# Expert rows scaled by their gate and added by the scatter into output rows that hold the residual

## What was changed

`y_rows` is gone. As soon as a tile of the residual is ready, SyncE stores it to the output tensor. The gates are split in three bf16 parts and brought to the order of the blocks by sixteen one-hot matmuls, into `gate_of` (row by block). ScalarE's copy of an expert block scales each row by its gate. The scatter addresses the output tensor's token rows and adds (`compute_op=ALU.add`). The combining stage is removed. Some small router tables move to where `h2` lies, so VectorE waits for the residual's stores before it writes them; the table has two parts instead of three.

```diff
@@ SyncE
+            out_t = out[0].rearrange("(t p) d -> t p d", p=P)
+            for t in range(T):
+                sp.wait_ge(c_h2, 2 * t + 4)
+                sp.dma_start(out_t[t], h2[:, t, :]).then_inc(h_stored, 16)
...
             wait_alone(sp, y_stored, last_b * 16 + 16)
-            sp.wait_ge(unit_used, last_b * UNITS + (UNITS + 2))
-            y_t = y_rows.rearrange("(t c p) d -> p t c d", p=P, c=TOP)
-            for i in range(4):
-                sp.dma_start(y_tiles[:, i, :, :], y_t[:, i, :, :]).then_inc(s_y[i], 16)
-            for i in range(4):
-                sp.wait_ge(s_y[i], 48)
-                sp.dma_start(y_tiles[:, 4 + i, :, :], y_t[:, 4 + i, :, :]).then_inc(s_y[i], 16)
-            out_t = out[0].rearrange("(t p) d -> t p d", p=P)
-            for t in range(T):
-                sp.wait_ge(f_out, t + 1)
-                sp.dma_start(out_t[t], h2[:, t, :]).then_inc(out_stored, 16)
-            sp.wait_ge(out_stored, 16 * T)
@@ TensorE
-                    last = pe.matmul(psum[:, 2, 0:3 * NB], pos_hot[:, c, t, :],
+                    last = pe.matmul(psum[:, 2, 0:2 * NB], pos_hot[:, c, t, :],
...
+            def gate_rows():
+                pe.wait_ge(r_gates, 1)
+                n = 0
+                for t in range(T):
+                    for c in range(TOP):
+                        last = pe.matmul(psum[:, 7, 0:3 * NB], pos_hot[:, c, t, :],
+                                         blk_gates[:, c, t, :, :].rearrange("p a b -> p (a b)"),
+                                         start=(n == 0), stop=(n == TOP * T - 1))
+                        n += 1
+                last.then_inc(r_gate_rows, 1)
...
             pe.sem_inc(unit_used, 2)
+            gate_rows()
             gather_tp(1)
@@ ScalarE
-                act.copy(y_sb, banks(2, 2)).then_inc(y_act, 1)
+                gate = gate_of[:, 0:1] if first else gate_of[:, bass.ds(b, 1)]
+                act.activation(y_sb, banks(2, 2), ACT.Copy, scale=gate).then_inc(y_act, 1)
@@ VectorE
+            dve.wait_ge(h_stored, 16 * T)
             for c in range(TOP):
...
-                step(dve.tensor_scalar(blk_vals[:, c, :, 2, :], blk_hot[:, c, :, :], float(c), None, ALU.mult))
...
-            step(dve.scalar_tensor_tensor(row_f[:, 1, :], told[:, 1, :], float(P), row_f[:, 0, :], ALU.mult, ALU.add))
-            step(dve.scalar_tensor_tensor(row_f[:, 1, :], told[:, 2, :], float(P), row_f[:, 1, :], ALU.mult, ALU.add))
...
+            def split_gates():
+                step(dve.tensor_copy(gate_bits[:, 0, :, :], gates[:, :, :]))
+                step(dve.tensor_tensor(gate_rest[:, :, :], gates[:, :, :], gate_bits[:, 0, :, :], ALU.subtract))
+                step(dve.tensor_copy(gate_bits[:, 1, :, :], gate_rest[:, :, :]))
+                step(dve.tensor_tensor(gate_bits[:, 2, :, :], gate_rest[:, :, :], gate_bits[:, 1, :, :], ALU.subtract))
+                for c in range(TOP):
+                    for n in range(3):
+                        last = dve.tensor_tensor(blk_gates[:, c, :, n, :], blk_hot[:, c, :, :],
+                                                 over(gate_bits[:, n, :, c], 1, NB), ALU.mult)
+                last.then_inc(r_gates, 1)
...
-            for t in range(T):
-                dve.wait_ge(s_y[t % 4], 16 * (t // 4 + 3))
-                dve.scalar_tensor_tensor(h2[:, t, :], y_tiles[:, t, 0, :], gates[:, t, 0:1], h2[:, t, :], ALU.mult,
-                                         ALU.add).then_inc(f_part, 1)
-                dve.wait_ge(f_part, t + 1)
-                dve.scalar_tensor_tensor(h2[:, t, :], y_tiles[:, t, 1, :], gates[:, t, 1:2], h2[:, t, :], ALU.mult,
-                                         ALU.add).then_inc(f_out, 1)
@@ GpSimd
-                pool.indirect_dma_start(out=y_rows, out_offset=bass.IndirectOffsetOnAxis(ap=row_col[:, 0:1], axis=0),
-                                        in_=y_sb, in_offset=None, bounds_check=TOP * S - 1,
-                                        oob_is_err=False).then_inc(y_stored, 16)
+                pool.indirect_dma_start(out=out[0], out_offset=bass.IndirectOffsetOnAxis(ap=row_col[:, 0:1], axis=0),
+                                        in_=y_sb, in_offset=None, bounds_check=S - 1, oob_is_err=False,
+                                        compute_op=ALU.add).then_inc(y_stored, 16)
```

More of the change, by code:

```diff
@@ L97, in hybrid_block @@
     f_rows = nc.dram_tensor("f_rows", [S, D], F32).ap()
-    y_rows = nc.dram_tensor("y_rows", [TOP * S, D], F32).ap()
     with ExitStack() as ctx:
@@ L178, in hybrid_block @@
         hid = part(46592, DE)
-        pos_hot = part(41984, TOP, T, P, dt=BF16)
-        blk_vals = part(43008, TOP, T, 3 * NB, dt=BF16).rearrange("p c t (a b) -> p c t a b", a=3)
-        blk_hot = part(44160, TOP, T, NB)
+        pos_hot = part(32768, TOP, T, P, dt=BF16)
+        blk_vals = part(33792, TOP, T, 2 * NB, dt=BF16).rearrange("p c t (a b) -> p c t a b", a=2)
+        blk_hot = part(34560, TOP, T, NB)
+        blk_gates = part(35328, TOP, T, 3 * NB, dt=BF16).rearrange("p c t (a b) -> p c t a b", a=3)
         hot = part(47104, TOP, T, NE)
@@ L186, in hybrid_block @@
         e_all = part(48128, T, NG, EG)
-        row_f = part(48384, 2, NB)
+        row_f = part(48384, NB)
         logits = part(48480, T, NR)
-        y_tiles = part(0, T, TOP, D)
         ident = sb("ident", [P, P])
@@ L256, in hybrid_block @@
         empty = sb("empty", [P, NB])
-        row_i = sb("row_i", [P, 2, NB], I32)
+        row_i = sb("row_i", [P, NB], I32)
+        gate_rest = sb("gate_rest", [P, T, TOP])
+        gate_bits = sb("gate_bits", [P, 3, T, TOP], BF16)
+        gate_of = sb("gate_of", [P, NB])
         tok_col = sb("tok_col", [P, 1], I32)
@@ L325, in hybrid_block @@
         y_act = sem("y_act"); y_stored = sem("y_stored")
-        s_y = s_x
-        f_part = sem("f_part"); f_out = sem("f_out"); out_stored = sem("out_stored")
+        h_stored = sem("h_stored")
+        r_gates = sem("r_gates"); r_gate_rows = sem("r_gate_rows"); r_gate_of = sem("r_gate_of")
         class Plan:
@@ L1204, in _ @@
             high_unit(3, 3, 4)
+            act.wait_ge(r_gate_of, 1)
             pass_of(0, first=True)
@@ L1634, in _ @@
             dve.wait_ge(r_rows, 1)
-            told = psum[:, 2, 0:3 * NB].rearrange("p (a b) -> p a b", a=3)
+            told = psum[:, 2, 0:2 * NB].rearrange("p (a b) -> p a b", a=2)
             step(dve.tensor_scalar(empty[:, :], told[:, 0, :], 0.0, 65536.0, ALU.is_equal, ALU.mult))
             step(dve.scalar_tensor_tensor(empty[:, :], told[:, 0, :], 1.0, empty[:, :], ALU.subtract, ALU.add))
-            step(dve.scalar_tensor_tensor(row_f[:, 0, :], told[:, 1, :], float(P), empty[:, :], ALU.mult, ALU.add))
-            step(dve.scalar_tensor_tensor(row_f[:, 1, :], told[:, 1, :], float(P), row_f[:, 0, :], ALU.mult, ALU.add))
-            step(dve.scalar_tensor_tensor(row_f[:, 1, :], told[:, 2, :], float(P), row_f[:, 1, :], ALU.mult, ALU.add))
-            step(dve.tensor_copy(row_i[:, :, :], row_f[:, :, :]), r_table)
+            step(dve.scalar_tensor_tensor(row_f[:, :], told[:, 1, :], float(P), empty[:, :], ALU.mult, ALU.add))
+            step(dve.tensor_copy(row_i[:, :], row_f[:, :]), r_table)
             def low_xT(b):
@@ L1681, in _, with gather_gates @@
             step(dve.tensor_tensor(fresh_i[:, 2:NB], be_f[:, 2:NB], be_f[:, 1:NB - 1], ALU.not_equal), r_idx)
+            def split_gates():
[8 more added lines that the diff above has]
+                last.then_inc(r_gates, 1)
+            def gather_gates():
+                dve.wait_ge(r_gate_rows, 1)
+                told = psum[:, 7, 0:3 * NB].rearrange("p (a b) -> p a b", a=3)
+                step(dve.tensor_copy(gate_of[:, :], told[:, 0, :]))
+                step(dve.tensor_tensor(gate_of[:, :], told[:, 1, :], gate_of[:, :], ALU.add))
+                step(dve.tensor_tensor(gate_of[:, :], told[:, 2, :], gate_of[:, :], ALU.add), r_gate_of)
+            split_gates()
             last_b = dve.value_load(last_i[0:1, 0:1], min_val=NE - 1, max_val=NB - 2)
@@ L1690, in _ @@
             hidden(0)
+            gather_gates()
             low_unit(1, UNITS + 1)
@@ L1852, in tokens_of @@
                     wait_alone(pool, xg_landed, b * 16)
-                pool.tensor_copy(tok_col[:, :], row_i[:, 0, bass.ds(b, 1)]).then_inc(tok_ready, 1)
+                pool.tensor_copy(tok_col[:, :], row_i[:, bass.ds(b, 1)]).then_inc(tok_ready, 1)
             def gather(b):
@@ L1865, in rows_of @@
                     wait_alone(pool, y_stored, b * 16)
-                pool.tensor_copy(row_col[:, :], row_i[:, 1, bass.ds(b, 1)]).then_inc(row_ready, 1)
+                pool.tensor_copy(row_col[:, :], row_i[:, bass.ds(b, 1)]).then_inc(row_ready, 1)
             def scatter(b):
@@ L1890, in _ @@
             rows_of(0, first=True)
+            pool.wait_ge(h_stored, 16 * T)
             scatter(0)
```

## The computation

```python
def hierarchical_moe(f, ...):
    ...
    top_p, top_i = lax.top_k(e_prob, TOP_K_INNER)
    gate = (g_w[:, None] * top_p).reshape(-1)
    ...
    def expert_block(args):                      # 128 rows of one expert
        toks, gts, e = args
        xb = xt[toks]
        hid = jax.nn.silu(xb @ w_gate[e]) * (xb @ w_up[e])
        y = hid @ w_down[e]
        return y * gts[:, None].astype(y.dtype)
    ...
    out = jnp.zeros((n_tok, d), y.dtype).at[row_tok].add(y)

h = h + hybrid_mixer(rmsnorm(h), ...)
f = rmsnorm(h, ffn_norm[l])
h = h + hierarchical_moe(f, ...)
```

## Baseline

| | before |
|---|---|
| median of 3 runs | 1507.49 us (1498.18 to 1508.5) |
| the profiled execution | 1500.1 us, span 1498.3 us |
| PE busy | 1309.0 us, 87% |
| DVE busy | 977.3 us, 65% |
| ACT busy | 845.8 us, 56% |
| POOL busy | 443.5 us, 30% |
| DMA moved | 271.96 MB, mean 182 GB/s |
| q1, the weights and all plain DMAs | 74860 packets, 250.24 MB, 44.7% of 16 engines |
| q0, GpSimd's gathers and scatters | 10224 packets, 16.80 MB, 3.1% |
| chain that ended last | PE 69%, ACT 8%, DVE 8%, DMA 6%, issue 6% |

### Its profile

One profiled execution on the slowest core, in us unless ns is written; L12 is line 12 of the kernel. 1 busy time (PEld: TensorE's weight loads), 2 busy tenths in 40 slices (PEclk: granted clock), 3 DMA queues, 4 the chain that ended last, 5 costly groups with the idle time before them and its releaser, 6 DMA issues.

```text
span 1498.3 us, 21426 instructions
## 1 busy us (share of the span) xinstructions
PE 1309.0 (87%) x7148; PEld 1129.6 (75%) x7148; DVE 977.3 (65%) x1163; ACT 845.8 (56%) x1142; POOL 443.5 (30%) x458
## 2 busy tenths in 40 slices
PE   4879898989889898899935999999999999999980
PEld 3879797878878787678834887878788778778860
DVE  3346567354463625634466888888888888889855
ACT  4357576354463624511123777777777777778740
POOL 2410143254453521010001343343333333333310
PEclk9979999999999999899966999999999999999995
DMA  6210101020101002041135799999987996997848
GB/s 178 72 43 1 43 1 43 1 57 1 57 19 43 33 1 113 1 183 42 42 127 175 288 372 367 350 371 350 365 336 298 377 384 231 385 366 299 347 159 342
DMA packets 86291, 271.96 MB, mean 182 GB/s; under 512 B 14548, under 2 KB 39380, under 8 KB 69852
## 3 DMA queue, kind: packets, MB, share of 16 engines
q1 hardware_dynamic: 74860, 250.24, 44.7%
q0 software_dynamic: 10224, 16.80, 3.1%
q10 hardware_dynamic: 1152, 4.19, 0.7%
HBM read 281.65 MB, written 26.77 MB: 206 GB/s over the span
## 4 chain that ended last, share of the span: by engine, by line
PE 69%; ACT 8%; DVE 8%; DMA 6%; issue 6%; SPq 1%; POOLq 0%; POOL 0%; DVEq 0%; ACTq 0%
PE psum L595 56%; PE psum L717 5%; DMA arena<-in_expert_w_gate_dram 5%; PE psum L686 2%; ACT arena L999 2%; PE psum L699 2%; PE psum L855 2%; PE psum L584 1%; ACT unit_hi_w L1153 1%; ACT w_hi_r L928 1%; PE psum L807 1%; DVE unit_lo_w L1556 1%; DVE xT_lo L1645 1%; ACT arena L974 1%; DVE arena L1708 1%
## 5 line engine op out<-in xcount | busy, mean ns | idle before, releaser
L1556 DVE TENSOR_TENSOR unit_lo_w<-arena,unit_hi_w 128x2048 fp32r<-128x2048 f32 x210 | 478.6, 2289 | 93.5 <-ACT unit_hi_w L1153 93.1
L1153 ACT CAST unit_hi_w<-arena 128x2048 fp32r<-128x2048 f32 x210 | 400.6, 1913 | 106.5 <-DMA arena<-in_expert_w_down_dram 53.4
L595 PE MATMUL psum<-unit_hi_w,xT_hi 128*128 128x512 f32 x560 | 224.0, 400 | 19.6 <-DVE xT_lo L1645 17.0
L595 PE MATMUL psum<-unit_hi_w,xT_lo 128*128 128x512 f32 x560 | 220.4, 394 | 0.0
L595 PE MATMUL psum<-unit_lo_w,xT_hi 128*128 128x512 f32 x560 | 219.9, 393 | 0.0
L595 PE MATMUL psum<-w_hi_r,aT_hi 128*128 128x384 f32 x512 | 179.1, 350 | 16.4 <-DVE w_lo_r L401 10.1
L595 PE MATMUL psum<-w_hi_r,aT_lo 128*128 128x384 f32 x512 | 173.2, 338 | 0.0
L595 PE MATMUL psum<-w_lo_r,aT_hi 128*128 128x384 f32 x512 | 173.2, 338 | 0.0
L717 PE MATMUL psum<-arena 128*128 128x128 f32 x816 | 120.6, 295 | 39.7 <-ACT arena L974 38.0
L1323 DVE CUSTOM_DVE_ANT_0 arena<-psum,arena 128x640 f32<-128x640 f32 (+7 forms) x96 | 66.9, 721 | 133.5 <-PE psum L686 128.8
L1858 POOL DMA_INDIRECT arena<-f_rows,tok_col x36 | 63.5, 1763 | 291.3 <-issue 270.3
(11 more groups left out here) (210 smaller groups left out, 2314.8 us busy)
## 6 DMA issues: line engine op xcount, KB each, us to landing
arena<-in_expert_w_up_dram SPq DMA_DIRECT2D x72, 1024.0 KB
arena<-in_expert_w_gate_dram SPq DMA_DIRECT2D x72, 1024.0 KB
arena<-in_expert_w_down_dram SPq DMA_DIRECT2D x70, 1024.0 KB, 6.6
arena<-in_w_in_dram SPq DMA_DIRECT2D x17, 512.0 KB, 5.3
arena<-y_rows SPq DMA_DIRECT2D x8, 1024.0 KB, 10.2
arena<-in_x_dram SPq DMA_DIRECT2D x8, 512.0 KB, 6.5
w_out_in<-in_w_out_dram SPq DMA_DIRECT2D x1, 4096.0 KB
arena<-in_x_dram SPq DMA_DIRECT2D x2, 2048.0 KB, 10.8
```

The source lines that it names most:

```text
L595: last = pe.matmul(out, lhs, rhs, start=start and n == 0, stop=stop and n == 3 * len(pairs) - 1)
L1153: act.copy(unit_hi_w[u][:, :, :], unit_in[u]).then_inc(unit_hi, 1)
L1556: dve.tensor_tensor(unit_lo_w[u][:, :, :], unit_in[u], unit_hi_w[u][:, :, :].bitcast(F32), ALU.subtract) \
```

## Forecast, written ahead of the run

It took TensorE to bound the expert loop, with DMA at 0.89, and a matmul-free chain the end. -32 + 2 + 4 + 2 = -24 from 1500.1 us gave 1476, raised to 1478 us; range 1465 to 1492.

## Timing with the edit

The edit saved 0.67% of the run time.

The kernel with the change takes 1491.46 us (median of 10 runs, 1486.47 to 1499.61) against 1501.78 us for the kernel before (median of 10 runs, 1498.18 to 1508.5). The ratio is 0.9933, with a 95% interval of 0.9915 to 0.995: faster by 0.7%, about 10 us. The profiled execution took 1490.25 us, its span is 1488.5 us.

What follows compares the result with a forecast made beforehand.

Steps and rivals of the forecast that it cites:

- The 2 us put on top of the sum: Whole kernel: forecast moved from 1476 to 1478 us because the median before stood 7 us above the profiled run.
- The removed stage, -32 us: Behind the last scatter: read-back, sixteen VectorE operations and output stores go, 33.4 us less 1.5 for the program's end.
- The adding scatter's reads in the loop, +4 us: Expert loop: the scatter also reads its rows, 8.4 MB in all, taking from the DMA share that feeds weights.
- No wait for the buffer: Expert loop: scatter landed in 9.1 us and has about 16 us of an 18.3 us block before its buffer is wanted.
- The path to a slower kernel: Expert loop: adding scatter lands in over 20 us, 35 blocks each wait 2 us or more, weights held up; 1530 us.
- The last scatter, +2 us: End of the kernel: the last scatter, 3.18 us before, takes 2 us more because it adds.
- Gate tables and early stores, +2 and 0: Before the experts: gate split and sixteen matmuls, once, partly in idle time, +2; residual's 4.2 MB stored while DMA nearly idle, 0.
- ScalarE's scaling, 0: Expert blocks: ScalarE scales by the gate in the copy that it made anyway, at no cost.

## Review

### Why the prediction missed

The main cause of the outcome: the scatter that adds costs about 21 us. Its packets hold the DMA engines for longer than those of a plain scatter (alone on the engines 1.53 us of each engine instead of 0.57), in a loop where the same engines bring the weights at a share of 0.9. The removed stage gave most of what was hoped for, and the adding took back two thirds of it. With the adding taken out alone the kernel took 1469.46 us, instead of 1491.46 with it and 1501.98 before the change; with the adding put alone into the kernel before it took 1522.18 us. With the weight loads shortened, so that the engines stand at 0.6, the kernel took 1457.17 us with the adding and 1458.14 without.

The prediction was 1478 us, in a range of 1465 to 1492, from a sum of -24 us; the time moved by -10. The median of 1491.46 stood just inside the range. It had the direction, and more than half of its sum was missing. That the median lies in the range owes more to the width of the range than to the sum. Of the chances, 0.86 stood on faster by over 1% and only 0.06 on a change within 1%, which is what came (0.7%). The 2 us put on top of the sum came from a median before of 1507.49 us, over three runs; over ten it is 1501.78, 2 us above the profiled run and not 7.

The difference of the two spans, put together from the traces: -29.6 us for the removed stage, +14.0 for the adding in the loop, +2.5 for the loop with the plain scatter against the loop before, +2.3 for the adding in the last scatter, +1.0 ahead of the first scatter, in all -9.8. Point by point:

- **The removed stage, -32 us: nearly right.** The stretch behind the last scatter's landing was 33.4 us, of which 1.5 were left for the program's end. With a plain scatter the stretch from the last scatter to the end fell from 36.6 us to 7.0, by 29.6. The end behind the landing took 1468.9 - (1461.9 + 3.2) = 3.8 us, not 1.5.
- **The adding scatter's reads in the loop, +4 us: this is the step that failed.** It was mis-sized by a factor of about four: the loop from first to last scatter grew from 619.7 to 636.2 us, +16.5, of which 14.0 go when the adding alone is taken out; put alone into the kernel before, the adding gave +16.0. The mechanism was named (reads that take from a DMA share of 0.89 which feeds the weights), but +4 was given without a working. The prediction's own numbers give more: 8.4 MB of reads at the loop's 340 GB/s would be an estimated 25 us of the engines. The profile counts no more bytes for the adding; it shows the engines held longer, 10.5% of the loop for GpSimd's queue instead of 7.3%, 19 us of each. How much of this becomes time of the kernel was not worked out either. The share of 0.89 is an average over 540 us, and 11.6% of the loop's chain already lay in loads of gate weights before; with the adding it is 24.6%. Here 19 us of each engine went with 16.5 us of the loop.
- **No wait for the buffer: right.** The scatter was said to have some 16 us before its buffer is wanted. The scatters of the loop landed after 11.0 us instead of 9.2, and ScalarE's copy shows no wait for one. (A block takes 619.7 / 34 = 18.2 us, where the prediction has 18.3.) The path to a slower kernel (landing in over 20 us, a wait in each block, 1530 us) did not happen. Its 1530 was also too low for its own terms: 35 waits of 2 us on -32 + 2 + 2 from 1500.1 us are 1542, without the weights. The loss came by the weights.
- **The last scatter, +2 us: right.** It landed after 6.1 us instead of 3.2, and the whole stretch from its start to the end is 9.3 us against 7.0 with the plain one, +2.3.
- **Gate tables and early stores, +2 and 0: right within what one trace shows.** The first scatter came at 843.0 us instead of 842.0; with the plain scatter, where nothing else is different ahead of it, it came at 839.7. VectorE's split of the gates ran from 796.51 to 800.24 us, in a gap in which it waited for the first gathered rows, and the residual's stores went out between 657 and 756 us. (GpSimd also waits for them ahead of its first scatter, in a line that the shortened diff leaves out.)
- **ScalarE's scaling, 0: right for the time.** The copy takes 1.12 us instead of 1.02, and with everything but the adding in place the loop took 622.2 us, against 619.7 before; whether these 2.5 us are the scaling's or one trace's chance is open.

The Trainium skill, "Collectives: The Full Stack", section "The bandwidth ceiling: the fold count and why AG ≠ RS ≠ AR", says of a reduce-scatter in a ring that it is slower than an all-gather, which copies, not because the adding costs cycles but because the add needs two source reads, and that it reaches about half of its rate. The last scatter here, alone on the engines, is dearer than such a factor of two: 1.53 us of each engine against 0.57, 2.7 times. No run here shows the source reads. The measurement decides for this case, where no ring is involved, the rows are single ones of 4 KB and one of the sources is the destination.

What stays open: whether an engine is held by the read of the destination row, by the order of read and write, or by something else in the adding path. The traces show only that the packets take longer. That room on the engines makes the adding free was shown with shortened weight loads, whose packets are smaller too, and to a few us only.

### What to carry to other kernels

Price an adding DMA by the time for which it holds the DMA engines, not by the bytes that the profile counts for it. One that runs alone in a trace gives a first estimate, and here too high a one: 0.96 us more of each engine, 34 times, is 33 us, where GpSimd's queue took 0.65 us more for each block, 22 us in all, and the loop grew by 16.5. Before putting it into a loop, look whether loads stand in that loop's chain of waits. In this kernel, at a mean DMA share of 0.9 with loads in the chain, there was no room; with the weight loads shortened and a share of 0.6, the adding cost nothing that four runs could show. Such a change then compares a fixed stage removed (30 us here) with a small cost paid for each block (0.5 us, 34 times).

### What the hardware showed that was not expected

The packets and bytes of an adding scatter are counted as those of a plain one (144 packets and 0.21 MB in both), and the profile's HBM reads fell by just the 8.39 MB of the read-back, from 281.65 to 273.26 MB. So neither count shows anything read for the adding. What shows its price is the queue's share of the engines, for the last scatter 1.53 us of each engine against 0.57. GpSimd's own instruction also grew, in its shortest case from 0.98 us with the plain scatter to 1.57, and with the shortened weight loads, where it grew as well (0.97 to 1.57), the kernel was no slower.
